# A decoder step in split float32: one contiguous 1 MB block of weights per unit of work

### What is the reference?

```python
h = rms_norm(x, g_pre_mix)
proj = h @ w_in                        # 1024 -> 4608: glu | q | k | v | gates
u = glu[..., :512] * sigmoid(glu[..., 512:])
conv_d = silu(layer_norm(depthwise_conv31(u))) @ w_conv_out
att_d = stick_breaking(q, k_all, v_all, att_bias) @ w_att_out
merged = sigmoid(gate_conv) * conv_d + sigmoid(gate_att) * att_d
x = x + rms_norm(merged @ w_o, g_post_mix)
hf = rms_norm(x, g_pre_ffn) @ w_ffn_in                      # 1024 -> 2 * 2816
x = x + rms_norm((silu(hf[..., :2816]) * hf[..., 2816:]) @ w_ffn_out, g_post_ffn)
```

### What was edited?

All weights go into one array in device memory, in order of use. Row `128 u + p` of it is what partition p needs of unit u: 2048 floats, 8 KB end to end. The host builds it ahead of the launch (`weight_units`), and joins the two halves of `w_ffn_in` there. Each unit then has one transfer, 44 transfers of `w_ffn_in` become 22, and the semaphore of a slot counts 16 per unit instead of 32. The 8 pieces of units 0 and 1 are cut from the same rows: still 2 KB per partition each. Destinations, buffers, waits, and the instructions of the other engines stay.

```diff
 def build(nc, x_t, x_own, cache_k, cache_v, table, rows, state_t, params, g_post, consts,
-          w_in, w_conv, w_att, w_o, w_ffi, w_ffo, y_out, k_out, v_out, u_out):
+          w_units, y_out, k_out, v_out, u_out):
     tiles = lambda w: w.rearrange("(k p) c -> p k c", p=P)
-    W = {"in": tiles(w_in), "conv": tiles(w_conv), "att": tiles(w_att), "o": tiles(w_o), "ffi": tiles(w_ffi), "ffo": tiles(w_ffo)}
+    unit_v = w_units.rearrange("(u p) c -> u p c", p=P)
...
-                if m == "ffi":
-                    for half in range(2):
-                        sp.dma_start(w_raw[:, slot, 0:nk, FC * half:FC * half + FC],
-                                     W[m][:, k0:k0 + nk, col + FF * half:col + FF * half + FC]).then_inc(sem, 16)
-                else:
-                    sp.dma_start(w_raw[:, slot, 0:nk], W[m][:, k0:k0 + nk, col:col + UC]).then_inc(sem, 32)
+                sp.dma_start(w_raw[:, slot, 0:nk], unit_v[u, :, 0:nk * UC].rearrange("p (k c) -> p k c", c=UC)).then_inc(sem, 16)
...
-                sp.dma_start(w_raw[:, k // KU, k % KU], W["in"][:, k, COL_K:COL_K + UC]).then_inc(s.ld_piece[k], 16)
+                sp.dma_start(w_raw[:, k // KU, k % KU], unit_v[k // KU, :, UC * (k % KU):UC * (k % KU) + UC]).then_inc(s.ld_piece[k], 16)
...
-                act.wait_ge(s.raw_loaded[u % RAW], 32 * (u // RAW + (u % RAW >= 2)))
+                act.wait_ge(s.raw_loaded[u % RAW], 16 * (u // RAW + (u % RAW >= 2)))
...
+def weight_units(f):
+
+    w = {"in": f["w_in"][0], "conv": f["w_conv_out"][0], "att": f["w_att_out"][0], "o": f["w_o"][0],
+         "ffi": f["w_ffn_in"][0], "ffo": f["w_ffn_out"][0]}
+    out = np.zeros((len(UNITS), P, KU * UC), np.float32)
+    for u, (m, k0, nk, col) in enumerate(UNITS):
+        rows = w[m][P * k0:P * (k0 + nk)]
+        part = np.concatenate([rows[:, col:col + FC], rows[:, FF + col:FF + col + FC]], axis=1) if m == "ffi" else rows[:, col:col + UC]
+        out[u, :, 0:nk * UC] = part.reshape(nk, P, UC).transpose(1, 0, 2).reshape(P, nk * UC)
+    return out.reshape(-1, KU * UC)
```

More of the change, by code:

```diff
@@ L1203 @@
         "cache_k": np.ascontiguousarray(f["cache_k"][0].reshape(-1, C)), "cache_v": np.ascontiguousarray(f["cache_v"][0].reshape(-1, C)),
-        "rows": rows, "params": params, "g_post": g_post, "consts": consts,
-        "w_in": f["w_in"][0], "w_conv": f["w_conv_out"][0], "w_att": f["w_att_out"][0], "w_o": f["w_o"][0],
-        "w_ffi": f["w_ffn_in"][0], "w_ffo": f["w_ffn_out"][0]}
+        "rows": rows, "params": params, "g_post": g_post, "consts": consts, "w_units": weight_units(f)}
     maps = []
@@ L1216 @@
     names = ["x_t", "x_own", "cache_k", "cache_v", "table", "rows", "state_t", "params", "g_post", "consts",
-             "w_in", "w_conv", "w_att", "w_o", "w_ffi", "w_ffo"]
+             "w_units"]
     outs = {"y_out": (OWN, D), "k_out": (C, OWN), "v_out": (OWN, C), "u_out": (C, NUT)}
```

### Where does the old version spend its time?

How to read it: one execution, slowest core, us unless ns; L and a number is a source line. 1 busy time by engine, 2 the same in 40 slices (tenths; PEclk the granted TensorE clock), 3 DMA queues, 4 the chain that set the end, 5 groups by cost and what they waited for, 6 DMA issues and landing times.

```text
span 275.6 us, 3533 instructions; the slowest of 8 cores (272.7 to 275.6 us)
## 1 busy us (share of the span) xinstructions
PE 252.3 (92%) x1255; PEld 166.7 (61%) x1255; DVE 215.4 (78%) x303; ACT 175.9 (64%) x258; POOL 29.8 (11%) x23
## 2 busy tenths in 40 slices
PE   7899999999998999999968999999998978898880
PEld 6899977868575656856535665666654534453440
DVE  0687888999989999996938567999766767786663
ACT  2698966322388999749336449978647566649640
POOL 0000440000058880000000000000000000000000
PEclk9799999999999999999995599999999999999997
DMA  6999999997069999999779999999999999999601
GB/s 138 295 281 317 318 295 311 313 296 149 0 140 287 312 315 320 289 330 226 169 221 271 313 250 289 286 284 267 299 250 301 271 310 319 296 304 318 234 1 40
DMA packets 47865, 70.43 MB, mean 256 GB/s; under 512 B 3220, under 2 KB 26516, under 8 KB 47780
## 3 DMA queue, kind: packets, MB, share of 16 engines
q1 hardware_dynamic: 46568, 66.01, 83.3%
q0 software_dynamic: 1280, 4.20, 4.3%
HBM read 69.38 MB, written 0.82 MB: 255 GB/s over the span
## 4 chain that ended last, share of the span: by engine, by line
PE 48%; DMA 28%; ACT 9%; DVE 8%; issue 4%; SPq 1%; DVEq 0%; ACTq 0%
PE ps L642 19%; DMA w_raw<-w_ffo 11%; PE ps L589 10%; PE ps L522 9%; DVE w_lo L957 7%; DMA w_raw<-w_ffi 7%; DMA w_raw<-w_o 7%; ACT w_hi L767 5%; PE ps L539 2%; DMA xT<-x_t 1%; PE ps L709 1%; PE ps L678 1%; PE ps L699 1%; ACT L758 1%; PE ps L532 1%
## 5 line engine op out<-in xcount | busy, mean ns | idle before, releaser
L957 DVE TENSOR_TENSOR w_lo<-w_raw,w_hi 128x2048 fp32r<-128x2048 f32 (+1 forms) x58 | 130.2, 2251 | 36.1 <-ACT w_hi L767 36.1
L767 ACT CAST w_hi<-w_raw 128x1024 fp32r<-128x1024 f32 (+1 forms) x116 | 113.9, 1035 | 46.7 <-DMA w_raw<-w_ffi 14.8
L1036 DVE SCALAR_TENSOR_TENSOR yc<-uT,params,yc 128x98 f32<-128x98 f32 x120 | 28.2, 307 | 0.0
L642 PE MATMUL ps<-w_lo,hfH 128*68 128x512 f32 x88 | 24.2, 397 | 2.8 <-DVE w_lo L957 2.8
L642 PE MATMUL ps<-w_hi,hfH 128*68 128x512 f32 x88 | 24.8, 399 | 0.7 <-ACT w_hi L767 0.6
L642 PE MATMUL ps<-w_hi,hfL 128*68 128x512 f32 x88 | 23.8, 393 | 0.0
L642 PEld LDWEIGHTS ps<-w_lo,hfH 128*68 128x68 f32 x88 | 11.6, 138 | 13.0 <-DVE w_lo L957 6.1
L1169 POOL DMA_INDIRECT pages<-cache_k,idx x8 | 12.6, 1577 | 59.1 <-DVE idx L1011 29.5
L642 PEld LDWEIGHTS ps<-w_hi,hfL 128*68 128x68 f32 x88 | 12.1, 138 | 8.1
L642 PE MATMUL ps<-w_hi,hoH 128*68 128x512 f32 (+1 forms) x56 | 16.9, 423 | 0.0
L642 PE MATMUL ps<-w_lo,aH 128*68 128x512 f32 x44 | 12.6, 403 | 4.0 <-DVE w_lo L957 3.8
(11 more groups left out here) (177 smaller groups left out, 382.1 us busy)
## 6 DMA issues: line engine op xcount, KB each, us to landing
w_raw<-w_ffi SPq DMA_DIRECT2D x44, 512.0 KB
w_raw<-w_in SPq DMA_DIRECT2D x16, 1024.0 KB
w_raw<-w_ffo SPq DMA_DIRECT2D x10, 1024.0 KB
w_raw<-w_o SPq DMA_DIRECT2D x4, 1024.0 KB
xT<-x_t SPq DMA_DIRECT2D x8, 258.0 KB, 7.5
w_raw<-w_in SPq DMA_DIRECT2D x8, 256.0 KB, 7.7
w_raw<-w_conv SPq DMA_DIRECT2D x2, 1024.0 KB
w_raw<-w_att SPq DMA_DIRECT2D x2, 1024.0 KB
```

The lines of the kernel that those rows point to most:

```text
L642: last = pe.matmul(ps[0:n, b, :], rows_[:, k0 + kk, r0:r0 + n], w[:, u % SPL, kk], start=(first and q == 0 and kk == 0), stop=(done and q ...
L767: act.copy(w_hi[:, u % SPL, k0:k1], w_raw[:, u % RAW, k0:k1]).then_inc(s.hi_done, 1)
L957: dve.tensor_tensor(w_lo[:, u % SPL, 0:nk], w_raw[:, u % RAW, 0:nk], w_hi[:, u % SPL, 0:nk], ALU.subtract).then_inc(s.lo_done, 1)
L1036: tap = dve.scalar_tensor_tensor(out=yc[:, k], in0=uT[:, k, w:w + NY], scalar=dw(k, w), in1=yc[:, k], op0=ALU.mult, op1=ALU.add)
```

### How long did it take before?

| | |
|---|---|
| time, median of 3 runs (lowest, highest) | 279.2 us (278.48 to 279.68) |
| the profiled execution: span of core 5, from its first to its last instruction | 275.6 us |
| spans of the 8 cores in it | 272.7 to 275.6 us |
| TensorE busy | 252.3 us (92%) |
| VectorE busy | 215.4 us (78%) |
| ScalarE busy | 175.9 us (64%) |
| moved by DMA in the span | 70.43 MB, mean 256 GB/s |

### What did the forecast say?

DMA loads were taken to bound the last two fifths, then TensorE the feed-forward. Last matmul 268.2 − 15.2 + 1.0 − 1.5 = 252.5; with 7.4 the span is 259.9, plus 3.6 gives 263.5 us, range 257 to 274.

### Faster or slower?

Faster: a run takes 2.9% less time than it did.

The changed kernel takes 270.75 us (median of 4), the kernel before 278.84 in the same measurement: ratio 0.9705, with an interval from 0.9665 to 0.9744. The profile is of an execution of 270.07 us.

A forecast was written before the change was run, and what follows sets the result against it.

The forecast's parts named there:

- The rate: Loads of units 30 to 59: 8 KB packets at 48.1 ns per KB, 3.1 us per unit, 89.9 us in all.
- the rival with 480 ns and more: Every load from unit 24 on slower, 8 KB packets stalling as in `gpost`'s stretch: 5.2 us per unit, time 319; chance 0.10.
- The first rival: Load rate stays, set by memory's share per core; only units 25 to 29 gain, or nothing: 277 to 279; chance 0.10.
- the second: Rate rises less and DMA stays the bound, 3.4 us for every unit: 269.7; chance 0.16.
- TensorE is late next: Feed-forward: TensorE's work, 2.86 us a unit, 93.4 us in all, sets the end; last matmul at 253.0 at best.
- the 1.0 us given back for late loads: Toward the feed-forward's end, loads at 3.1 us against TensorE's 2.86 use up their lead: 1.0 us of gain lost.
- The gathers: Key pages: engines pass 8 KB of weights between 4 KB packets, about 1.1 us per page, within 2.3 of slack: cost 0.
- The first 8 pieces keep their 2 KB packets: 0: Start of the kernel, pieces of units 0 and 1: packet size unchanged, so no change in time, 0 us.
- up to 121 us: nothing on the path: Before 121 us TensorE is always busy; only DMA's backlog shrinks, taking 3.0 us off unit 24, ends 0 and 5.
- I take 3.0 off unit 24: Units 14 to 23 pass faster, so unit 24 lands 3.0 us earlier, 139.2 instead of 142.2.
- The clock, 1.5 us: TensorE's lower clock at 146.6 to 158.5: earlier unit 24 closes most of the gap before it, 1.5 of 6 us regained.
- Outside the span: Timed median 279.2 lies 3.6 us above the profiled span of 275.6; the 3.6 was kept in the forecast.

The follow-up runs named there:

- third kernel: Changed kernel with the 8 pieces contiguous and each unit still one contiguous megabyte and one transfer, but in 2 KB runs: 272.33 us, ratio 0.985 to the kernel before.
- second kernel: Kernel before with only the 8 pieces of units 0 and 1 read as 2 KB runs 8 KB apart: 277.43 us, ratio 1.005 to the kernel before.

### Why was the forecast right in its sign and half off in its size?

**The rate: right.** One term carried the gain: 8 KB packets at 48.1 ns per KB, 384 ns. Measured: 388.6. The line through the two quiet packet sizes with the stall of the smaller packets on top was a fair guide, and so was the choice against `gpost`'s packets: the rival with 480 ns and more did not come, though packets of that price do exist, in the stretch where I found them (572 ns in 126 to 134). The first rival, that the rate stays, is ruled out by ff, and the second had 3.4 us a unit; even 2 KB runs give 3.2 in the third kernel (99.4 ns times 32), and there DMA does stay the bound. The page's rule that I weighed, of the Trainium skill, "DMA: Bandwidth & Descriptors", the section on small descriptors, would have the layout change nothing here; the trace disagrees, 1 KB packets cost 57 ns per KB and 8 KB packets 48.5. Only the last doubling, from 4 to 8 KB, is as flat as that rule says.

**TensorE is late next: right.** Forecast were 94.4 us from the first feed-forward matmul to the last, 93.4 and 1.0 given back; measured 95.2 on core 0 and 95.3 in the mean, TensorE busy 35.00 of 35.00 us at 334 GB/s. A unit takes 2.85 us there (2.86 in the forecast): casts start at 196.89 and, five units on, at 211.14. The forecast's 2.77 for a unit of `w_ffn_out` does not follow from the earlier trace rows, whose 0.22 us a matmul give 2.64, but in the trace groups of four start 0.93 us apart (255.51, 256.43, 257.35, 258.30), and three of them make 2.79. One thing in it was wrong: the casts do wait for DMA again from unit 46 on, where from unit 30 on they were to wait for TensorE alone; the 1.0 us given back for late loads covers it. The gathers cost nothing, as forecast: on core 0 TensorE waits 0.3 us for one page.

**"The first 8 pieces keep their 2 KB packets: 0": wrong, and it costs 3.1 us in the mean.** I looked at the size of the runs and not at where they lie. A piece's runs were 18 KB apart and are 8 KB apart now. It is shown that this alone delays the start (second kernel), that contiguous pieces undo it on the same chip (78.6 to 75.1), and that neither the power of two nor, by themselves, the units behind them are the reason. Why 8 KB is bad and 32 KB is not stays open. In "up to 121 us: nothing on the path" the ends were 0 and 5 us of gain; a loss had no place there.

**"I take 3.0 off unit 24": wrong, +0.5 in the mean instead.** Half of the step is there: unit 23 lands 2.2 us after `gpost`'s issue, 4.0 before. But unit 24 then lands 18.8 us behind it, 16.6 before. I had taken the stretch of `gpost` and `xo` as a constant. It is work on few engines, each with 17 of the 68 rows: 17 packets of 8 KB at 607 ns, 17 of 4 KB at 212 and a unit's 32 of 2 KB at 83 are 10.3 + 3.6 + 2.7 = 16.6 us, which is the measured number. In the changed kernel the other engines go on with 8 KB packets of later units instead of running dry: 17 times 572 ns, 17 times 282 and 8 times 508 are 9.7 + 4.8 + 4.1 = 18.6. (The 572 and 508 are means over both kinds of 8 KB packets, in 126 to 134 and 134 to 142.) That the packets are dearer is measured, that the busy neighbours are the reason is argued. It is not all: with 2 KB packets around, the stretch is 17.9 us in the second kernel and 15.5 in the third. That the stretch hangs on the few engines is shown: split in 64 and 4 rows it is 6.9 us instead of 16.2 in the kernel before. The semaphore of unit 24 shows them too: on core 0 of the changed kernel 12 of its 16 counts come by 132.8 us, the last four between 144.0 and 145.2. The Trainium skill, "DMA: Bandwidth & Descriptors", the section on why a DMA increments its semaphore by 16, has the rule behind it: a transfer is spread over the largest number of engines up to 16 that divides its outer size, so 68 rows go over 4 and 64 over 16. The sum of 16.6 and the split agree with it.

**The clock, 1.5 us: wrong, and the 1.2 us in the mean are luck.** The term rested on unit 24 coming earlier, and it came later. Core 0 has its gap of 2.02 us and 0.58 afterwards; the same stretch takes 20.4 us on it as on core 5 before. In the mean the lower clock takes 1.8 us from the stretch between unit 24 and the first feed-forward matmul before, and 1.9 after. Some 1.0 us of the 1.2 is instead what units 25 to 27 gain: they are cast 8.1 us after unit 24 in all, before 9.1. That an early unit 24 does give the clock back is shown by the kernels with both changes (8 KB units and `gpost` and `xo` split), in which the granted clock is 1.00 in all of 142 to 162.

**The slowest core is not the mean.** I worked the sum out on one core and said nothing of the others. In the kernel before a core that is late catches up: the first feed-forward matmuls started between 157.6 and 162.6, the spans ended within 2.9 us. In the changed kernel it keeps what it is late: 158.9 to 165.6, and spans within 6.8 us. The slowest was 1.2 us above the mean and is 3.7 above it: 2.5 us of the gain stay there. It is not the one execution: in the executions that the ratios count, the spans lie within 1.7 to 6.1 us before and 6.8 to 12.0 after. That the bound decides this, loads that let a late core catch up and TensorE that does not, is argued and not shown, and two kernels speak against it. In both the loads are the bound and nothing is caught up: the second kernel, with starts from 158.9 to 167.0 and spans within 9.5 us, and the kernel before with the split, with starts from 152.8 to 158.9 and spans within 5.7 us. Where unit 24 is no longer late (pieces contiguous and split) TensorE is the bound, the starts lie within 2 us, and the spans within 2.4. The cause stays open.

**Outside the span: 1.8, not 3.6.** In the execution shown 270.07 less 268.3 are 1.8, and as much in the other executions of either kernel. The other 1.8 of my 3.6 was that the profiled execution of the kernel before was a short one. This one helped: 263.5 + 3.3 + 2.7 + 1.5 + 0.8 for the four stretches of the page's core, + 0.1 for the tail, − 1.8, gives 270.1, and 270.07 was measured.

### What carries over to other kernels?

Price a load by the time of one packet of its size in the traffic of its own stretch, and look at where its runs lie as well as how long they are: here a megabyte laid out for one big transfer made the eight small transfers that shared it slower. Before a change of layout, count the engines of the small transfers in the same queue: one of 68 rows held the next unit for 16 us, and the split by 64 and 4 was worth as much as contiguous pieces, and more. And when a bound moves from the loads to an engine, work the sum out for the latest core too: here the slowest core gained 2.5 us less than the mean.

### What did the runs show of the hardware?

- Price of a packet, in ns per KB, in full traffic (190 to 225 us): 57 at 1 KB, 50 at 2 KB, 48 at 4 KB, 48.5 at 8 KB. Over 10 us 4 KB runs moved 351 GB/s on one core.
- 2 KB runs at 8 KB distance cost 135 to 143 ns where 18 KB cost 123 to 126, 32 KB 120 and contiguous ones 111 to 117, in the first 20 us; 8448 bytes cost 134. This was not expected, and its cause is not known.
- Next to transfers of 68 rows an 8 KB packet takes longer: 576 ns in 126 to 134 in the changed kernel, 478 with the transfers split (same chip), 385.5 in 190 to 225. The means hold both kinds of 8 KB packets.
- At equal size a unit's place matters little: 103.6 ns for scattered 2 KB packets, 101.2 for contiguous ones (226 to 250, same chip).
